# PSUM by single banks in turn, in place of four fixed pairs of banks

## The edit

A table, made before the program, hands out the banks in turn: one bank for a use that writes one, two adjacent ones otherwise, and bank 0 again where two do not fit before the end. There are 8 semaphores, counted up at the use's first bank, in place of 4. `take` waits for the last use of each bank that it takes, so for one or two uses. The order of the work, the instructions that compute and their readers stay.

```diff
+ONE_BANK = ("su", "cb", "ut", "st", "gx", "ga", "t")
+
+def banks_of_uses():
+    out, last, seen, b = {}, {}, [0] * 8, 0
+    for k in psum_order():
+        n = 1 if k[0] in ONE_BANK or k[0] == "gc" and k[2] < PRE else 2
+        if b + n > 8:
+            b = 0
+        out[k] = (b, seen[b], [p for p in {last[i]: 0 for i in range(b, b + n) if i in last}])
+        seen[b] += 1
+        last.update((i, k) for i in range(b, b + n))
+        b = (b + n) % 8
+    return out
...
     def bank(key, h=0):
-        b = 2 * (PSN[key] % 4) + h
+        b = BANKS[key][0] + h
...
     def free(ins, key):
-        ins.then_inc(s_free[PSN[key] % 4], 1)
+        ins.then_inc(s_free[BANKS[key][0]], 1)
 
     def wait_freed(eng, key):
-        eng.wait_ge(s_free[PSN[key] % 4], PSN[key] // 4 + 1)
+        eng.wait_ge(s_free[BANKS[key][0]], BANKS[key][1] + 1)
...
         def take(key):
             assert next(order) == key, key
-            n = PSN[key]
-            if n >= 4:
-                pe.wait_ge(s_free[n % 4], n // 4)
+            for p in BANKS[key][2]:
+                wait_freed(pe, p)
...
-            b0, b1 = bank(full_key, 0), bank(full_key, 1)
+            b0 = bank(full_key, 0)
+            b1 = bank(full_key, 1) if kind not in ONE_BANK and not (kind == "gc" and key[1] < PRE) else b0
```

More of the change, by code:

```diff
@@ L118 @@
 PSN = {k: i for i, k in enumerate(psum_order())}
+ONE_BANK = ("su", "cb", "ut", "st", "gx", "ga", "t")
[10 more added lines that the diff above has]
+    return out
+BANKS = banks_of_uses()
 def weight_order():
@@ L303, in bank @@
     def bank(key, h=0):
-        b = 2 * (PSN[key] % 4) + h
+        b = BANKS[key][0] + h
         return PSALL[:, 512 * b:512 * b + 512]
     def pair(key):
-        b = 2 * (PSN[key] % 4)
+        b = BANKS[key][0]
         return PSALL[:, 512 * b:512 * b + 1024]
@@ L314, in build_program @@
     s_full = sem("psum_full")
-    s_free = [sem("psum_free%d" % i) for i in range(4)]
+    s_free = [sem("psum_free%d" % i) for i in range(8)]
     s_x = [sem("x_loaded%d" % i) for i in range(8)]
```

## The computation

```python
x = layer_norm(ALPHA * x + 0.5 * swiglu(x, ffn1_w_in, ffn1_w_out), ln1_g, ln1_b)
# token_mixer:
#   cb, cc, ch, su, g_conv, g_ssm = split(x @ w_in)
#   y_conv = (cb * causal_depthwise_conv(cc * ch)) @ conv_w_out
#   s = gelu(s5_scan(su)); ga, gb = split(s @ w_glu); y_ssm = ga * sigmoid(gb)
#   mix = (sigmoid(g_conv) * y_conv + sigmoid(g_ssm) * y_ssm) @ w_out
x = layer_norm(ALPHA * x + mix, ln2_g, ln2_b)
x = layer_norm(ALPHA * x + 0.5 * swiglu(x, ffn2_w_in, ffn2_w_out), ln3_g, ln3_b)
e = (p @ ple_w_in) * sigmoid(x @ ple_w_gate)
x = layer_norm(ALPHA * x + e, ln4_g, ln4_b)
```

## The kernel as it stood

| what | value |
|---|---|
| time before, median of 3 (lowest, highest) | 1534.44 us (1532.04, 1537.09) |
| the profiled execution: time, span | 1536.32 us, 1535.2 us (core 6) |
| spans of the 8 cores | 1528.7 to 1535.2 us |
| mean granted TensorE clock, by core | 0.976 to 0.980 |
| PE busy | 1427.9 us (93%) |
| DVE busy | 716.6 us (47%) |
| ACT busy | 422.8 us (28%) |
| the chain that ended last, by engine | PE 81%, DVE 10%, issue 3%, DMA 3%, ACT 2%, POOL 1% |

### Its profile

How to read it: one execution, slowest core, us unless ns; L and a number is a source line. 1 busy time by engine, 2 the same in 40 slices (tenths; PEclk the granted TensorE clock), 3 DMA queues, 4 the chain that set the end, 5 groups by cost and what they waited for, 6 DMA issues and landing times.

```text
span 1535.2 us, 19872 instructions; the slowest of 8 cores (1528.7 to 1535.2 us)
## 1 busy us (share of the span) xinstructions
PE 1427.9 (93%) x6996; PEld 663.0 (43%) x7136; DVE 716.6 (47%) x1180; ACT 422.8 (28%) x608; POOL 127.2 (8%) x168
## 2 busy tenths in 40 slices
PE   3998999999997999999979999999999889999993
PEld 1444444444443444444434444444444344444441
DVE  0688444378367311135651222436845741113476
ACT  2112323431324311123331111233232341111332
POOL 1000000000002000011210000000000110001111
PEclk9999999999899999999989999999989999999997
DMA  9696850334733398470459992012383309664111
GB/s 149 95 143 129 144 138 1 75 50 69 113 79 55 70 150 133 73 96 28 93 102 169 196 182 55 1 56 49 62 138 83 55 28 166 117 115 54 43 42 55
DMA packets 45040, 140.27 MB, mean 91 GB/s; under 512 B 19216, under 2 KB 27408, under 8 KB 34192
## 3 DMA queue, kind: packets, MB, share of 16 engines
q0 software_dynamic: 25376, 106.96, 43.3%
q1 hardware_dynamic: 19568, 32.03, 6.7%
HBM read 235.45 MB, written 10.49 MB: 160 GB/s over the span
## 4 chain that ended last, share of the span: by engine, by line
PE 81%; DVE 10%; issue 3%; DMA 3%; ACT 2%; POOL 1%; DVEq 0%; ACTq 0%; POOLq 0%
PE psall L537 36%; PE psall L550 17%; PE psall L597 4%; PE psall L679 4%; DVE arena L968 2%; PE psall L649 2%; DVE arena L991 2%; PE psall L704 2%; DMA arena<-ffn_w_in 2%; PE psall L647 2%; PE psall L684 2%; PE psall L633 2%; PE psall L585 2%; PE psall L692 2%; PE psall L715 2%
## 5 line engine op out<-in xcount | busy, mean ns | idle before, releaser
L537 PE MATMUL psall<-arena 128*128 128x512 bf16 x2758 | 612.8, 381 | 37.9 <-DMA arena<-ffn_w_in 26.7
L537 PEld LDWEIGHTS psall<-arena 128*128 128x128 bf16 x2816 | 275.8, 98 | 369.3 <-issue 44.1
L1172 DVE TENSOR_TENSOR arena<-arena,psall 128x512 bf16<-128x512 f32 x176 | 121.0, 688 | 417.7 <-ACT arena L819 401.4
L550 PE MATMUL psall<-arena 128*128 128x512 bf16 x1378 | 305.2, 379 | 2.0 <-ACT arena L897 0.4
L819 ACT ACTIVATE arena<-psall 128x512 f32<-128x512 f32 x176 | 105.0, 597 | 475.5 <-PE psall L537 433.0
L550 PEld LDWEIGHTS psall<-arena 128*128 128x128 bf16 x1408 | 137.0, 98 | 163.2 <-issue 1.3
L773 ACT ACTIVATE arena<-arena 128x1024 bf16<-128x1024 f32 (+1 forms) x64 | 67.6, 1057 | 232.2 <-DVE arena L968 225.5
L968 DVE SCALAR_TENSOR_TENSOR arena<-arena,psall 128x1024 f32<-128x1024 f32 x48 | 58.6, 1220 | 126.6 <-PE psall L550 116.1
L945 DVE TENSOR_TENSOR arena<-arena 128x16 f32<-128x16 f32 (+8 forms) x188 | 98.7, 525 | 20.7 <-ACT arena L814 2.8
L434 POOL TENSOR_TENSOR arena<-arena 128x1 f32<-128x1 f32 x64 | 69.4, 1085 | 407.2 <-DVE arena L982 407.2
L1003 DVE SCALAR_TENSOR_TENSOR arena<-arena 128x1024 f32<-128x1024 f32 x64 | 82.0, 1284 | 25.8 <-POOL arena L434 24.4
(11 more groups left out here) (121 smaller groups left out, 975.3 us busy)
## 6 DMA issues: line engine op xcount, KB each, us to landing
arena<-ffn_w_in POOLq DMA_DIRECT2D x44, 1024.0 KB, 13.1
arena<-ffn_w_out POOLq DMA_DIRECT2D x8, 1536.0 KB, 20.4
arena<-ffn_w_out POOLq DMA_DIRECT2D x8, 1280.0 KB, 19.2
arena<-x SPq DMA_DIRECT2D x16, 512.0 KB, 18.7
arena<-mix_w_g_ssm POOLq DMA_DIRECT2D x8, 1024.0 KB, 10.2
out<-arena SPq DMA_DIRECT2D x16, 512.0 KB, 2.7
arena<-mix_w_g_conv POOLq DMA_DIRECT2D x8, 768.0 KB, 7.5
arena<-x_t POOLq DMA_DIRECT2D x4, 1024.0 KB, 12.9
```

What stands on the lines that cost most here:

```text
L537: ins = pe.matmul(bank(key, h), lhsT=w[:, k, c0:c0 + 128], rhs=XT[:, k, th * 512:(th + 1) * 512], start=k == 0, stop=k == 7)
L550: ins = pe.matmul(bank(key, h), lhsT=H[:, k, s * 128:(s + 1) * 128], rhs=WOUT[:, k, h * 512:(h + 1) * 512], start=k == 0, stop=k == NF - 1)
L1172: free(dve.tensor_tensor(H[:, f, th * 512:(th + 1) * 512], TMPA[u % 2], bank(key, 1), ALU.mult), key)
```

## Measured

New time over old: 0.998, so close to no change.

The changed kernel takes 1532.3 us (median of 12 executions; 1534.04 us before, also of 12). The ratio is 0.998, with a 95% interval of 0.9971 to 0.9989. That is about 3 us less (0.002 x 1534 = 3.1; 1.7 to 4.4 us by the interval).

The account below looks back on a forecast made before the run. TensorE was taken to bound the kernel, with only its waits for banks recoverable: 5.1 + 0.8 = 5.9 us, less 0.5 us, so 1534.4 - 5.4 = 1529.0 us, range 1525.5 to 1533.0 us.

Parts of the forecast that it names:

- That few waits are for banks, and that the long ones are for data: TensorE's longest waits, 21.2 us before the gates and 19.4 us before the transposes, are for layer norm data; two waits are for banks.
- The sum of the two bank waits: In the mixers, gx 2 waiting for cb 3's banks (5.1 us) and cc 2 for a ut (0.8 us) both go: 5.9 us.
- That the lead is kept: TensorE, 2.9 us earlier, reaches y 0 at 378.9 us, after VectorE reads gc 6 at 378.6 us; 0.5 us taken off.
- VectorE's own gain: Behind gx, VectorE works almost without a pause and gains only the 0.35 us for which it waited for gc 0.
- That the second wait of a two-bank use costs nothing: The second wait in `take` should cost nothing, since TensorE's queue runs ahead.
- The strongest way to the other side: In the pg/pe stage and at seams, late readers hold TensorE: some 30 uses, 0.3 us each, less 5.4 us won; 1538 us.

## Afterwards

### Why the prediction was right on the sign and too large in size

I had forecast 1529.0 us, within 1525.5 to 1533.0 us; measured were 1532.3 us, inside the range but near its upper end, and of the outcomes the one within 0.3% came, to which I had given 0.40. That the time lies so near is partly luck: the gain was larger than I had it and the loss behind it much larger, and the two errors partly cancel.

The main cause of the measured outcome is one wait. With fixed pairs TensorE stopped for 2.5 us in each mixer, until VectorE had read the product cb 3, whose pair of banks the second half of gx 2 was to take, although the unit gx 2 needs one bank and none of cb's data. With single banks the wait is gone: from the mixer's first product to the last gx TensorE takes 76.7 us in place of 80.4. With this one wait put back into the changed kernel, it took 1535.01 us, 0.9998 of the kernel before (0.9989 to 1.0007), so the rest of the allotment brings nothing that shows by itself. Up to the last gx the change gained 7.3 us in the two mixers; 5.1 us of that were lost again before the mixers' small products (the y units) were through, for which I had taken off 0.5 us. The change as a whole brought about 3 us (ratio 0.998), where I had forecast 5.4 us.

- **That few waits are for banks, and that the long ones are for data.** Right. The 21 us before the gates and the 19 us before the transposes are still there, 21.3 and 19.3 us. The Trainium skill, "Trainium Kernel Development and Optimization", Best Practices, says that consistent bubbles can mean that SBUF or PSUM ran out; this case agrees for one bubble of 2.5 us a mixer, and not for the long ones.
- **The sum of the two bank waits, 5.1 + 0.8 = 5.9 us.** Right in kind, too small: the stretch shrank by 7.3 us. On some cores the pause cost more than its length. In the kernel before, the clock fell to 1.2 GHz for a while at the pause, on 6 of 8 cores in the first mixer and on 3 of 8 in the second (2.6 and 1.3 us in the mean of the 8 cores); in the changed kernel it fell on none. Where it fell, the stretch from the mixer's first product to the last gx had taken 80.9 to 81.2 us, elsewhere 79.3 to 79.5; after the change it takes 76.6 to 76.8 us on every core.
- **That the lead is kept: TensorE "just fits" behind VectorE, less 0.5 us.** This is the step that failed. I had compared TensorE's new arrival at the first y unit (378.9 us) with VectorE's reading of the unit gc 6, whose banks it takes (done at 378.6 us), at this one point, with 0.3 us between them. It did not fit: on core 6 TensorE was there by about 377.6 us (376.69, the start of the last four products before y 0, and 0.86 us), since it had gained more than the 2.9 us, while VectorE had read gc 6 at 378.1 us (377.39 + 0.69). VectorE's own gain, which I had put at 0.35 us, was 0.94 us. So TensorE now waits for banks of gc that VectorE has not yet read, 0.89 us a mixer, 1.8 us in all. And it goes on: behind these pauses, TensorE's stretch of small products (128 columns, the y units) took 21.7 us for 20.1, another 3.3 us in all. In the mean of the 8 cores 0.2 us of that are further waits for VectorE; the rest goes with the clock, which was at 1.2 GHz for 16.4 us a mixer in place of 11.7 (the trace's clock records, from y 0 to 5 us past the end of the y units). A term for the clock was missing altogether, here and at the pause.
- **What limited the gain.** VectorE first. With two products, 2.53 us together, left out of each of VectorE's four output rotations in a mixer, the changed kernel lost these waits, and up to the end of the y units it was 6.4 us ahead of the kernel before, in place of 2.3 (the kernel before was not run with that relief). With the clock held at 2.4 GHz instead, by wide products in the y units, it was only 3.0 us ahead of the kernel before with the same products by these stretches, since TensorE then waited 0.83 us for VectorE's next unit, gc 7; by the median time of the slowest core it was 5.1 us ahead, so how much the clock alone held back is not settled. With both, 6.8 us by the stretches. So the pause that left gx came back, smaller, at the same slow reader.
- **That the second wait of a two-bank use costs nothing.** As far as can be seen, right: outside the mixers the kernel became 0.3 us shorter in all, and with the one wait put back the time was that of before.
- **The strongest way to the other side, a late reader at the seams of the gate stage.** Such a wait appeared before the embedding's products, 2.5 us in two, and it cost nothing that shows: the waits of the gates for the layer norm's data shrank by as much (21.2 to 18.8 us).

What stays open: why the small products hold the lower clock longer after the change (16.4 us for 11.7). With VectorE relieved it was 12.8 us, so most of it goes with VectorE's work or with the 0.9 us of pauses ahead of them; but the relief also moves the moment at which the small products begin, and no run separates these. A pause alone does not do it: with single banks for cb and gx alone, TensorE waited 2.7 us before gc 4, and the lower clock held for 10.7 us in the same stretch and for 2.1 us between gx and y 0.

### What to carry to other kernels

A buffer's wait that another engine ends is worth its length only as far as that engine has slack behind it: follow the late reader to the next place where its results gate the leading engine, at every unit and not at one, before the wait is put into a sum. Buffers handed out by what each use needs helped here only once all of the short uses up to the point at which the reader had caught up fitted at once; with cb and gx alone on single banks, a pause of 2.7 us stood a few units later. And count the clock with a pause: here the pause of 2.6 us, put back by itself, cost TensorE 2.8 us in the mean on the cores whose clock stayed up and 4.3 us on those where it fell.

### What the runs showed of the hardware

TensorE's clock can be at its lower level while TensorE is busy without a pause: from gc 2 to the first st, mostly y units, core 6 of the changed kernel was busy 15.55 of 15.55 us at a granted clock of 0.50, the 1.2 GHz level. It fell without a wait just ahead, too: in the kernel before, y 0 followed gc 7 without one, and from y 0 to gc 2 the clock was 0.71. Through the 512-column products from gc 4 to y 0 it had been 1.00, 2.4 GHz. With 14 products of 512 columns in place of 24 of 128 columns, for the same 3.0 us a unit at the full clock, the clock stayed at 2.4 GHz on all 8 cores and the stretch fell from 20.1 to 15.54 us, in a kernel whose waits were the same. That is 4.5 us a mixer that no view of waits or busy time shows; the mean granted clock of a stretch does.

A short pause, too, was followed by the lower level on some cores and not on others: the same 2.5 us before gx on 6 of 8 cores in one mixer and 3 of 8 in the other, and, put back by itself, on 2 and 4 of 8. The Trainium skill, "TensorE: Matmul & The Clock Gate", A second HAM failure mode: psum-queue depth-cycling, tells of a kernel in which small idle spells of TensorE between groups, from cycling through PSUM's banks, made the clock swing between its two levels. The traces here agree only in part: the changed kernel, with waits for banks ahead of the y units, had 16.4 us a mixer at 1.2 GHz there, and without these waits, with VectorE relieved, 12.8 us; but the kernel with single banks for cb and gx alone, with a longer wait (2.7 us) further ahead, had 10.7 us.
